# Folding the first norm's root into the projection outputs, and reordering the first loads

### What is the reference?

```python
def rms_norm(x, g):
    xf = x.astype(jnp.float32)
    y = xf * lax.rsqrt(jnp.mean(xf * xf, axis=-1, keepdims=True) + EPS)
    return (y * g.astype(jnp.float32)).astype(x.dtype)
...
hn = rms_norm(h, attn_norm[l])
proj = jnp.matmul(hn, w_in[l])
...
dq, dk, dv, sq, sk, sv = [proj[..., offsets[i]:offsets[i + 1]] for i in range(len(PROJ_SIZES))]
```

### What was edited?

Only the gain is multiplied into the rows ahead of the transpose. The root of each token is multiplied in when the projection leaves PSUM: for values it is a scale per partition on ScalarE, for queries and keys VectorE multiplies by a tile that holds each token's root along the free axis on all partitions. TensorE makes that tile with five matmuls against the identity, and ScalarE copies it out of PSUM. The queries' copies move from ScalarE to VectorE. The first weight piece is loaded as two halves with a semaphore each, ahead of the second tile of x; the gain is loaded from ScalarE's queue; GpSimd issues the small loads once the last tile of x is in; the rest of the second weight piece is computed by VectorE in place of GpSimd. TensorE turns the next tile after the first step of this one, where it did so before it. ScalarE's norms stand behind the turned tiles in its order. The reload of the gain's buffer and the product of the router's weights come later in the list.

```diff
-ON_ACT = {"q", "v", "vm"}
+ON_ACT = {"v", "vm"}
...
+        rstd_rep = gain[:, 0:KEYS]
...
                 if t == 0:
-                    sp.dma_start(gain[:, :], attn_norm.to_broadcast([P, D])).then_inc(ld_gain, 16)
-                if t == 1:
-                    load_in(0)
+                    for half, done in enumerate((ld_first, piece_in[0])):
+                        k = slice(4 * half, 4 * half + 4)
+                        sp.dma_start(piece_view(0, "in")[:, k, :], w_in_p[:, k, IN_COLS[0]:IN_COLS[0] + 256]).then_inc(
+                            done, 16)
...
+            pool.wait_ge(ld_x[TT - 1], 16)
+            pool.dma_start(onehot_sb, onehot).then_inc(ld_onehot, 16)
...
-            for half in range(2):
-                pool.wait_ge(piece_hi, 3 + half)
-                pool.tensor_tensor(w_lo[:, 2 + half, :], raw_half(1, half), w_hi[:, 2 + half, :].bitcast(F32),
-                                   ALU.subtract).then_inc(pool_lo, 1)
...
+            act.dma_start(gain[:, :], attn_norm.to_broadcast([P, D])).then_inc(ld_gain, 16)
...
-            row_norm(0)
-            for i in range(1, 5):
-                row_norm(i)
-                turned_rows(i - 1)
-                if i == 1:
-                    split_hi(0)
-                if i == 3:
-                    split_hi(1)
-            turned_rows(4)
+            turned_rows(0)
+            split_hi(0)
+            turned_rows(1)
+            row_norm(0)
+            turned_rows(2)
+            row_norm(1)
...
+            turned_rows(3)
+            act.wait_ge(rstd_ok, 2)
+            empty(0)
+            split_hi(1)
+            turned_rows(4)
+            for i in range(2, 5):
+                row_norm(i)
+            act.wait_ge(rstd_ok, 5)
+            empty(1)
...
+                    for a in range(2):
+                        t = 2 * i + a
+                        ins = act.activation(v[:, g % 2, t, :], bank[:, 256 * a:256 * a + 256], ACT.Copy,
+                                             scale=rstd[:, t:t + 1])
...
+                    if (g, kind, i, s) == (0, "k", 0, 0):
+                        act.wait_ge(rep_ps, 1)
+                        act.activation(rstd_rep, S[:, 1, 1024 - KEYS:1024], ACT.Copy).then_inc(rep_ok, 1)
...
-                dve.scalar_tensor_tensor(out=hn[i % 2][r, :], in0=src, scalar=rstd[r, i:i + 1], in1=gain[r, :],
-                                         op0=ALU.mult, op1=ALU.mult).then_inc(rows_ok, 1)
+                dve.tensor_tensor(hn[i % 2][r, :], src, gain[r, :], ALU.mult).then_inc(rows_ok, 1)
...
                 if i == 0:
                     split_lo(0)
+                    scaled_rows_of(1)
                 if i + 2 < 5:
-                    normed_rows_of(i + 2)
+                    scaled_rows_of(i + 2)
+            split_lo(1)
...
+                if kind == "q":
+                    scale = HD ** -0.5 if PROJ[g][0] else -(HD ** -0.5)
+                    dve.scalar_tensor_tensor(out=q_t[:, g % 2, i, :], in0=bank, scalar=scale,
+                                             in1=rstd_rep[:, META:KEYS], op0=ALU.mult,
+                                             op1=ALU.mult).then_inc(proj_dve, 1)
+                    return
...
+                dve.tensor_tensor(k_t[:, g % 2, i // 2, at:at + HALF_KEYS], bank[:, 0:HALF_KEYS],
+                                  rstd_rep[:, at:at + HALF_KEYS], ALU.mult).then_inc(proj_dve, 1)
...
+                if o == 0 and s in (0, 2):
+                    pe.wait_ge(piece_hi, s // 2 + 1)
+                    pe.wait_ge(piece_lo, s // 2 + 1)
...
             for i in range(TT):
-                turn_tokens(i + 1)
                 pe.wait_ge(turn_hi, 2 * i + 2)
                 pe.wait_ge(turn_lo, 2 * i + 2)
                 for j in range(4):
                     step(i // 2, 4 * (i % 2) + j)
+                    if j == 0:
+                        turn_tokens(i + 1)
+
+            def replicate_rstd():
+                pe.wait_ge(rstd_ok, 5)
+                pe.wait_ge(turn_lo, 2 * TT)
+                first = 1024 - KEYS
+                pe.matmul(S[:, 1, first:first + META], rstd[0:META, 4:5].to_broadcast([META, P]),
+                          ident[0:META, 0:META], start=True, stop=True)
+                for t in range(TT):
+                    last = pe.matmul(S[:, 1, 512 + P * t:512 + P * t + P], rstd[:, t:t + 1].to_broadcast([P, P]),
+                                     ident[:, :], start=True, stop=True)
+                last.then_inc(rep_ps, 1)
```

More of the change, by code:

```diff
@@ L340, in hybrid_layer @@
         ld_gain = sem("ld_gain")
+        ld_first = sem("ld_first")
+        ld_logit = sem("ld_logit")
+        rep_ps = sem("rep_ps")
+        rep_ok = sem("rep_ok")
         ld_gain_next = sem("ld_gain_next")
@@ L349, in hybrid_layer @@
         piece_lo = sem("piece_lo")
-        pool_lo = sem("pool_lo")
         piece_used = sem("piece_used")
@@ L683, in _ @@
                       allow_small_or_imprecise_dtypes=True).then_inc(consts, 1)
-            for half in range(2):
-                pool.wait_ge(piece_hi, 3 + half)
-                pool.tensor_tensor(w_lo[:, 2 + half, :], raw_half(1, half), w_hi[:, 2 + half, :].bitcast(F32),
-                                   ALU.subtract).then_inc(pool_lo, 1)
+            pool.wait_ge(ld_x[TT - 1], 16)
+            pool.dma_start(onehot_sb, onehot).then_inc(ld_onehot, 16)
+            pool.dma_start(rel_sb[:, :], rel_table).then_inc(ld_onehot, 16)
+            for i, a in enumerate((lambda_q1, lambda_k1, lambda_q2, lambda_k2)):
+                pool.dma_start(lam_in[:, i, :], a.to_broadcast([P, HD])).then_inc(ld_small, 16)
+            column = "a d -> d a"
+            pool.dma_start(gain_col[:, 0:1], diff_norm.rearrange(column)).then_inc(ld_small, 16)
+            for half in range(2):
+                pool.dma_start(gain_col[HD * half:HD * half + HD, 1:2], sb_norm.rearrange(column)).then_inc(
+                    ld_small, 16)
+            pool.dma_start(ffn_col[:, :], ffn_norm[0].rearrange("(k p) -> p k", p=P),
+                           allow_slow_non_contiguous=True).then_inc(ld_logit, 16)
+            pool.dma_start(w_logit[:, :, 0:GROUPS], w_group[0].rearrange("(k p) n -> p k n", p=P)).then_inc(
+                ld_logit, 16)
+            pool.dma_start(w_logit[:, :, GROUPS:LOGITS], w_router[0].rearrange("(k p) n -> p k n", p=P)).then_inc(
+                ld_logit, 16)
             pool.wait_ge(bias_copied, 2)
@@ L717, in fill @@
                     pool.dma_start(slot_rows[i * P:(i + 1) * P, :], zero_rows).then_inc(st_empty, 16)
-                elif u == 10:
-                    pool.wait_ge(rows_ok, 5)
+                elif u == UNITS_OF_GROUP[3]:
+                    pool.wait_ge(proj_dve, emptied_count(OUTS.index((3, "q", 1))))
                     pool.dma_start(gain[:, :], ffn_norm.to_broadcast([P, D])).then_inc(ld_gain_next, 16)
@@ L857, in split_hi @@
             def split_hi(n, halves=(0, 1)):
-                act.wait_ge(piece_in[slot_of(n)], arrived(n))
+                if n > 0:
+                    act.wait_ge(piece_in[slot_of(n)], arrived(n))
                 if 2 <= n < HEAD_PIECES + 2:
@@ L862, in split_hi @@
                 for half in halves:
+                    if n == 0:
+                        act.wait_ge((ld_first, piece_in[0])[half], 16)
                     if n >= HEAD_PIECES + 2:
@@ L908, in empty @@
                 bank = PJ[:, o % 2, :]
[L909 to L914, removed]
+                if kind == "v":
+                    for a in range(2):
+                        t = 2 * i + a
+                        ins = act.activation(v[:, g % 2, t, :], bank[:, 256 * a:256 * a + 256], ACT.Copy,
+                                             scale=rstd[:, t:t + 1])
                 else:
-                    ins = act.activation(v_meta[:, g % 2, :], bank[0:META, 0:256], ACT.Copy)
+                    ins = act.activation(v_meta[:, g % 2, :], bank[0:META, 0:256], ACT.Copy, scale=rstd[0:META, 4:5])
                 ins.then_inc(proj_act, 1)
+            turned_rows(3)
[7 more added lines that the diff above has]
+            empty(1)
             def mixed_copy(n):
@@ L932, in _ @@
                     g, kind, i = OUTS[o]
+                    if o < 2:
+                        continue
+                    if (g, kind, i, s) == (0, "k", 0, 0):
+                        act.wait_ge(rep_ps, 1)
+                        act.activation(rstd_rep, S[:, 1, 1024 - KEYS:1024], ACT.Copy).then_inc(rep_ok, 1)
                     if s in (0, 3) and o in BEGINS:
@@ L1173, in split_lo, with scaled_rows_of @@
                                       ALU.subtract).then_inc(piece_lo, 1)
-            def normed_rows_of(i):
+            def scaled_rows_of(i):
                 r = slice(0, P) if i < 4 else slice(0, META)
                 src = h[:, i, :] if i < 4 else hm
-                dve.wait_ge(rstd_ok, i + 1)
+                dve.wait_ge(ld_x[i], 16)
                 if i >= 2:
```

(36 more changed lines are left out.)

### What did one profiled run look like?

How to read it: one execution, slowest core, us unless ns; L and a number is a source line. 1 busy time by engine, 2 the same in 40 slices (tenths; PEclk the granted TensorE clock), 3 DMA queues, 4 the chain that set the end, 5 groups by cost and what they waited for, 6 DMA issues and landing times.

```text
span 690.1 us, 10381 instructions
## 1 busy us (share of the span) xinstructions
PE 637.9 (92%) x3509; PEld 527.5 (76%) x3509; DVE 444.5 (64%) x590; ACT 423.2 (61%) x791; POOL 107.8 (16%) x149
## 2 busy tenths in 40 slices
PE   2999999999999999997962999999999999999994
PEld 2897888788878986776862788888888888888761
DVE  3622243233333544563637699999999999999956
ACT  4514455445445546453631688888888888888745
POOL 7210332211110000000022401111111111110034
PEclk9999999999999999999975899999999999999998
DMA  9961532210111111105735899999999999999437
GB/s 241 344 215 64 183 138 93 78 62 1 62 62 62 39 55 61 62 1 185 272 129 170 192 370 396 398 398 398 399 399 399 399 398 399 399 399 399 165 120 277
DMA packets 67685, 153.26 MB, mean 222 GB/s; under 512 B 3628, under 2 KB 15948, under 8 KB 67648
## 3 DMA queue, kind: packets, MB, share of 16 engines
q1 hardware_dynamic: 58672, 122.23, 49.7%
q0 software_dynamic: 8976, 30.54, 12.1%
HBM read 136.48 MB, written 17.62 MB: 223 GB/s over the span
## 4 chain that ended last, share of the span: by engine, by line
PE 84%; DVE 6%; DMA 4%; ACT 4%; issue 2%; SPq 0%; POOLq 0%; DVEq 0%; POOL 0%; ACTq 0%
PE S L1592 12%; PE S L1594 12%; PE S L1593 12%; PE PJ L1592 9%; PE PJ L1594 9%; PE PJ L1593 9%; PE S L1699 5%; PE PO L1735 4%; PE PO L1736 3%; PE PJ L1843 2%; PE TX L1721 2%; DMA raw<-in_w_in_dram 2%; PE TX L1796 1%; DVE w_lo L1172 1%; PE S L1971 1%
## 5 line engine op out<-in xcount | busy, mean ns | idle before, releaser
L1592 PE MATMUL S<-w_hi,act_hi 128*128 128x512 f32 x384 | 153.7, 400 | 4.6 <-ACT act_hi L1045 2.1
L1594 PE MATMUL S<-w_hi,act_lo 128*128 128x512 f32 x384 | 150.8, 393 | 0.0
L1593 PE MATMUL S<-w_lo,act_hi 128*128 128x512 f32 x384 | 150.5, 392 | 0.0
L1498 DVE TENSOR_TENSOR w_lo<-raw,w_hi 128x1024 fp32r<-128x1024 f32 x90 | 108.6, 1221 | 7.4 <-ACT w_hi L1086 3.0
L1086 ACT ACTIVATE w_hi<-raw 128x1024 fp32r<-128x1024 f32 x90 | 95.4, 1060 | 19.0 <-PE S L1594 19.0
L1592 PEld LDWEIGHTS S<-w_hi,act_hi 128*128 128x128 f32 x384 | 72.8, 190 | 19.8 <-ACT act_hi L1045 2.4
L1594 PEld LDWEIGHTS S<-w_hi,act_lo 128*128 128x128 f32 x384 | 72.8, 189 | 15.6
L1593 PEld LDWEIGHTS S<-w_lo,act_hi 128*128 128x128 f32 x384 | 72.9, 190 | 14.1
L1592 PE MATMUL PJ<-w_hi,act_hi 128*128 128x256 f32 (+1 forms) x224 | 77.5, 346 | 6.5 <-DVE w_lo L1172 2.8
L1251 DVE TENSOR_TENSOR_SCAN attn_buf<-attn_buf 128x144 f32<-128x144 f32 (+3 forms) x32 | 27.4, 857 | 82.4 <-ACT attn_buf L969 82.4
L1594 PE MATMUL PJ<-w_hi,act_lo 128*128 128x256 f32 (+1 forms) x224 | 72.2, 323 | 0.0
(11 more groups left out here) (237 smaller groups left out, 1126.7 us busy)
## 6 DMA issues: line engine op xcount, KB each, us to landing
raw<-in_w_down_dram SPq DMA_DIRECT2D x31, 1024.0 KB, 13.7
attn_buf<-in_w_gate_dram SPq DMA_DIRECT2D x16, 1024.0 KB, 13.5
raw<-in_w_in_dram SPq DMA_DIRECT2D x12, 1024.0 KB, 11.8
raw<-in_w_gate_dram SPq DMA_DIRECT2D x9, 1024.0 KB, 11.6
raw<-in_w_up_dram SPq DMA_DIRECT2D x9, 1024.0 KB, 11.6
attn_buf<-in_w_up_dram SPq DMA_DIRECT2D x8, 1024.0 KB, 13.1
v_buf<-in_w_up_dram SPq DMA_DIRECT2D x8, 1024.0 KB, 13.4
slot_rows<-rows POOLq DMA_DIRECT2D x15, 512.0 KB, 7.0
```

The lines of the kernel that those rows point to most:

```text
L1498: dve.tensor_tensor(w_lo[:, b, :], raw_half(m, half), w_hi[:, b, :].bitcast(F32), ALU.subtract).then_inc(piece_lo, 1)
L1592: pe.matmul(dst, lh, rh, start=start, stop=False)
L1593: pe.matmul(dst, lh, rl, start=False, stop=False)
L1594: return pe.matmul(dst, ll, rh, start=False, stop=stop)
```

### How fast was the old version?

| what | value |
|---|---|
| median of three runs | 689.81 us (687.84 to 693.44) |
| span of the profiled execution | 690.1 us |
| TensorE busy | 637.9 us, 92% of the span |
| VectorE busy | 444.5 us, 64% |
| ScalarE busy | 423.2 us, 61% |
| GpSimd busy | 107.8 us, 16% |
| 60 to 300 us: TensorE busy | 236.5 of 240 us |
| copy of the queries out of PSUM, ScalarE (line 911) | 8 times, 598 ns each |
| copy of the keys out of PSUM, VectorE (line 1234) | 16 times, 431 ns each |

### What did the forecast say?

The prediction took TensorE as the bound nearly everywhere, so only an earlier start counted: 3.8 - 3.1 + 2.7 + 2.2 - 1.3 - 1.0 = 3.3 us sooner, giving 686.5 us, range 682.5 to 690.5.

### Did it help?

About level: a run takes 0.37% more time than it did.

The changed kernel took 692.01 us against 688.33 us for the kernel before (medians of 20 runs each). The ratio is 1.0037, with a 95% interval of 1.0021 to 1.0052: by it the kernel is slower by about 2.5 us, where the plain medians are 3.7 us apart. It is a small loss that stands clear of the noise, and its size is known to about 1 us. What the traces show is therefore read between points inside the span.

The account below looks back on a forecast made before the run.

Parts of the forecast that it names:

- only what brings it sooner to the keys of the first group counts: Whole kernel: TensorE, busy 236.5 of 240 us from 60 to 300 us, sets the time, so only an earlier start helps.
- The start, 3.3 us sooner: Start, up to the first group's keys: 3.8 - 3.1 + 2.7 + 2.2 - 1.3 - 1.0 = 3.3 us, keys near 37.3 us.
- The first matmul: First projection: one half of the first weight piece is enough, so TensorE starts near 13 us, 3.8 us sooner.
- The turning of the second tile inside the first tile's steps: Start: second tile's rows stand behind both splits on VectorE; about 1.1 us waiting and 2.0 us transposes come back.
- The five small matmuls: Start, on TensorE: five added small matmuls cost 1.3 us, by the transposes' price.
- The term for ScalarE's last norms: Start, last tiles: ScalarE finishes their norms near 35.5 us and TensorE must await them, costing about 1 us.
- The term for the gap ahead of the last tile: Start, on TensorE: the gap before the last tile, which started only at 31.8 us, goes; gain 2.7 us.
- The term for the slow matmuls: Behind that gap: 24 matmuls at 0.21 instead of 0.12 us go with the gap; gain 2.2 us.
- Queries on VectorE at no cost: Later query copies: about 0.7 us on VectorE for 0.6 on ScalarE, with a whole output's time of slack; no cost.
- late query banks and 694 us: Strongest way to be wrong: VectorE empties eight query banks late, about 1 us of TensorE each, ending at 694 us.

### Why was the prediction wrong?

The prediction was 686.5 us (682.5 to 690.5), a gain of 3.3 us at the start and nothing behind it. Measured were 692.01 us against 688.33, slower by 0.37% by the ratio (0.21 to 0.52).

**The main cause.** The reload of the gain's buffer (a load that GpSimd issues), moved from attention unit 10 to unit 40, makes GpSimd wait for the last query of the fourth group, and the load of the third differential head's bias stands behind that wait. The bias so was ready at 265.76 us instead of 236.24 us, and TensorE stood still for 5.40 us, where it waits 1.11 us before. Moving the reload alone in the kernel before cost 0.64% (0.40 to 0.87), 4.4 us; moving it back behind the attention in the changed kernel turned 0.37% slower into 0.51% faster (0.21 to 0.82). The Trainium skill, "PSUM — Partial Sum Buffer", section "Engine vs sequencer instructions", says that the queues of ScalarE, VectorE and GpSimd are strictly first in, first out; the traces agree: GpSimd issued nothing for 56.45 us, though the buffer of that bias was free from about 229 us on. With the reload moved behind the attention, the load of that bias starts at 229.37 us.

**The step that failed** is "only what brings it sooner to the keys of the first group counts". It was drawn from TensorE's busy share, 236.5 of 240 us from 60 to 300 us. That share says that nothing waits now; it says nothing on a wait that the change puts in. The change has the new wait (the lines printed ahead of the prediction leave it out, and a sentence there says only that the reload comes later), and the prediction puts it at nothing without a reason: it has no term for the reload, and does not ask what stands behind the wait in GpSimd's list. The runs showed 5.40 us of standstill there, and 0.88% of the time, about 6 us, between the changed kernel with the reload ahead of the bias load and with it behind.

**The start, 3.3 us sooner.** The direction was right: the keys started 5.0 us sooner than in the trace I had read, and 3.0 us sooner than in a second trace of the same kernel. With the reload moved out of the way the whole change gained 0.51%, about 3.5 us. That this is near the 3.3 us of the sum is in part luck, as several terms missed, in both directions. The first matmul came at 12.69 us, forecast near 13. The turning of the second tile inside the first tile's steps took 1.97 us, as forecast, and 0.56 us of waiting, forecast 1.1. The five small matmuls took 1.2 us, forecast 1.3.

- The term for ScalarE's last norms, 1.0 us, was too large: they ended at 32.85 us, not near 35.5, and TensorE did not wait for them.
- The term for the gap ahead of the last tile, 2.7 us, was too large. From the start of the matmul ahead of it to the start of the one behind it was 2.60 us (29.18 to 31.78), and 0.82 us is left in the changed kernel (26.85 to 27.67), as the meta rows' transposes (0.67 us) stay: 1.8 us came back.
- The term for the slow matmuls, 2.2 us, was read from one trace (granted clock 0.68 from 30 to 35 us), and there only the first 16 of the 24 matmuls came 0.21 us apart. In the second trace the gap ahead of the last tile is also there, but the matmuls behind it came 0.12 us apart, and from that tile to the keys it was 7.13 us instead of 8.66: the term is 1.5 us, in some executions only.
- A gain is missing from the sum. At the very start the first 22 projection matmuls of the kernel before came 0.21 us apart (16 in its second trace), and only 6 in the changed kernel, whose matmuls came 0.12 us apart from 16.85 us on. Estimated from these counts, at 0.09 us each, that is 0.9 to 1.4 us.
- The sum was taken from 689.81 us, the median of three runs; twenty runs gave 688.33 us.

**Queries on VectorE at no cost.** No run speaks against it: a copy took 0.69 us there against 0.60, and with the queries back on ScalarE (and without their root) the kernel was as slow as the whole change, ratio 1.0036 (1.0009 to 1.0063). The way in which I thought the forecast could fail, late query banks and 694 us, named the wrong cause; that 694 lies near the measured 692 us is luck.

**A cost that I had not listed.** From the first scan of the attention to its last stick-breaking product the changed kernel took 141.67 us, the kernel before 140.99 us. Waits of TensorE in the changed kernel, 60 to 215 us (us in total, times, longest):

```profile
PE PO L1775 <- ACT attn_buf L1004: 1.0, 4, 0.3
```

Neither trace of the kernel before has this wait. Each values' bank is now emptied by two instructions on ScalarE, together 0.84 us where one took 0.60. At the first of the four waits (69.70 us, 0.30 us long) the next copy of turned attention weights starts 0.73 us behind the values' copy (69.14 - 68.41), in the second trace of the kernel before 0.49 us (71.76 - 71.27). That the one causes the other is read from this order, and no kernel changes it alone; the kernel with the queries back on ScalarE has the same four waits, so they are not the queries'.

### What carries over to other kernels?

When a change moves a wait or gives a buffer a second use, write down for that engine's own list what stands behind the wait, and when each of those was due before. A busy bottleneck engine shows that loads arrive early enough today, and a bias that was ready 29.6 us ahead of its use can be made late by one line on an engine that is busy for 15% of the span. And a gain that is read from one trace of the clock should be read from a second one before it enters a sum.

### What did the runs show of the hardware?

- A pause of 5.40 us in TensorE was followed by the lower clock: in the changed kernel the granted clock was 0.80 from 260 to 270 us and 0.90 from 270 to 300 us, and the eight matmuls right behind the pause took 2.08 us, where the same eight took 1.16 us in the kernel with the moved reload. They took 2.08 us in all three kernels that reload late (the changed one, the same with the queries back on ScalarE, and the kernel before with the late reload alone), whose clock from 270 to 300 us was 0.90, 0.87 and 0.83; with the bias loaded early it was 0.94 with the moved reload, and 0.94 and 1.00 in two traces of the kernel before. These are the levels of 1.2 and 2.4 GHz. The Trainium skill, "TensorE: Matmul & The Clock Gate", section "What's actually happening", describes the slow level as the default state, which activity releases; the trace agrees.
- A shorter pause brought it in one execution and not in another. Ahead of the last tile of the first norm the kernel before paused alike in two traces (1.03 us, eight small transposes, 0.62 us); in one the granted clock was 0.68 from 30 to 35 us and in the other 1.00 from 30 to 60 us, and from the last tile to the keys it was 8.66 us and 7.13 us.
- A transfer of the bias that was issued right behind the reload of 512 KB landed later: from its issue to the mask it was 4.21 us (265.76 - 261.55), and 3.09 us without the reload ahead of it (232.46 - 229.37). The other traces agree: 4.31 and 4.44 us behind a reload, 3.14 and 3.05 us without one. So about 1.1 of the 4.3 us go with the reload's transfer, and the rest with the wait.
- VectorE's product over 1024 columns took 3.35 us while GpSimd computed beside it, in both traces of the kernel before, and 1.28 us for the other tiles; in the changed kernel, where GpSimd computes nothing then, it took 1.20 us. The two are not the same operation (rows times root times gain before, rows times gain after), so the comparison inside the kernel before is the better one; no run changes GpSimd's work alone.
